# Modulation chunks in groups that share one PSUM region, first jobs in pairs, and down products dealt among up products

### Which function is being tuned?

```python
def modulation(cond, w, b, dtype):
    m = jax.nn.silu(cond.astype(F32)) @ w.astype(F32) + b.astype(F32)
    return [a[:, None, :].astype(dtype) for a in jnp.split(m, 6, axis=-1)]
...
def conv_ffn(h, rows, cols, w_up, conv_w, conv_b, w_down):
    bsz, n, _ = h.shape
    u = (h @ w_up).reshape(bsz, rows, cols, 2 * D_FF)
    u = lax.conv_general_dilated(u, conv_w[:, :, None, :].astype(u.dtype), window_strides=(1, 1),
                                 padding='SAME', dimension_numbers=('NHWC', 'HWIO', 'NHWC'),
                                 feature_group_count=2 * D_FF) + conv_b
    a, v = jnp.split(u, 2, axis=-1)
    return (jax.nn.silu(a) * v).reshape(bsz, n, D_FF) @ w_down
...
def trunk_layer(x, cond, i, p, rows, cols, cache):
    sh1, sc1, gt1, sh2, sc2, gt2 = modulation(cond, p['ada_w'][i], p['ada_b'][i], x.dtype)
    h = rms_norm(x, p['norm1'][i]) * (1 + sc1) + sh1
...
    x = x + gt1 * y.astype(x.dtype)
    h = rms_norm(x, p['norm2'][i]) * (1 + sc2) + sh2
    f = conv_ffn(h, rows, cols, p['ffn_w_up'][i], p['ffn_conv_w'][i], p['ffn_conv_b'][i], p['ffn_w_down'][i])
    x = x + gt2 * f.astype(x.dtype)
```

### What does the change do?

- The 48 chunks per layer go in one group of eight (ahead of the MLP's first job) and groups of four (layer 0: the last 8 of its own 48 in the first group, and twelve groups of four for the next layer). A group's chunks accumulate into one PSUM region: chunk c is placed two rows further by a shifted window of the condition matrix. One copy, one selecting product and one add serve the group.
- The first two jobs after a norm go through the eight steps together, in the MLP and in both projecting mixers.
- The second down product (4 pairs) is dealt, two jobs after each of up pairs 14 to 17; VectorE takes some down results inside a convolution; slots and the order of their release follow from a table.
- The pooling boxes are stored without their empty rows and lie elsewhere, so that the fourth layer's are loaded during the third layer's last down products.

```diff
+DOWNS = [(0, 8), (8, 4), (12, 6), (18, 4)]
+RUN_STARTS, RUN_ENDS = (0, 10), (9, 21)
+DOWNS_AFTER = {9: [(0, o) for o in range(8)], 21: [(2, o) for o in range(8)] + [(3, o) for o in range(8)]}
+for p in range(14, 18):
+    DOWNS_AFTER[p] = [(1, 2 * (p - 14)), (1, 2 * (p - 14) + 1)]
+TAKEN_INSIDE = {9: {7: 0}, 21: {5: 0, 9: 1}} | {p: {4: 0, 7: 1} for p in range(14, 18)}
...
+        slots += [2 * (p % 2), 2 * (p % 2) + 1]
+        for d, o in DOWNS_AFTER.get(p, []):
+            jobs.append(("down", *DOWNS[d], o))
+            slots.append(o % SLOTS if d == 3 else 2 * ((p + 1) % 2) + o % 2)
...
+GROUP, FIRST_GROUP = 4, 8
+def ffn_groups(layer):
+    if layer + 1 == DEPTH:
+        return {}
+    groups = {0: (0, START_MODS, FIRST_GROUP) if layer == 0 else (layer + 1, 0, FIRST_GROUP)}
+    places = (4, 8, 12, 16, 20, 24, 28, 32, 36, 52, 56, 60) if layer == 0 else (4, 10, 16, 20, 28, 32, 36, 52, 56, 60)
+    for i, q in enumerate(places):
+        groups[q] = (layer + 1, CHUNKS_MOD - GROUP * (len(places) - i), GROUP)
+    return groups
...
+            def first_pair(n, outs, h_at):
+                for k in range(KT):
+                    pe.wait_ge(h_ready, h_at + k + 1)
+                    wk = slice(k * P, (k + 1) * P)
+                    for i, ps in enumerate(outs):
+                        j, r = (n + i) % SLOTS, TILE_OF_JOB[n + i] % RAW
+                        if k == 0:
+                            pe.wait_ge(lo_done, n + i + 1)
+                        for u, (w, h) in enumerate(((w_hi[j], h_hi), (w_hi[j], h_lo), (w_lo[r], h_hi))):
+                            for c0, c1 in HALVES:
+                                mm = nc.tensor.matmul(ps[:, c0:c1], w[:, wk], h[:, k, c0:c1], start=(k == 0 and u == 0),
+                                                      stop=(k == KT - 1 and u == 2), skip_group_check=True)
+                        if k == KT - 1:
+                            mm.then_inc(job_done, 1)
...
-            def partial_sums(out, weights):
+            def partial_sums(out, weights, chunk=0, chunks=1):
...
-                        mm = nc.tensor.matmul(out[32 * g:32 * g + 32], cond[:, kt, :], weights(kt), start=(step == 0),
-                                              stop=(step == KT // GROUPS - 1), skip_group_check=True)
+                        c0 = kt * (P // GROUPS) + COND_AT - 2 * chunk
+                        mm = nc.tensor.matmul(out[32 * g:32 * g + 32], cond[:, c0:c0 + P // GROUPS], weights(kt),
+                                              start=(step == 0 and chunk == 0),
+                                              stop=(step == KT // GROUPS - 1 and chunk == chunks - 1), skip_group_check=True)
...
+            def mod_group(ps, m):
+                size = MOD_GROUPS[m][3]
+                for chunk in range(size):
+                    t = TILE_OF_MOD[FIRST_CHUNK[m] + chunk]
+                    pe.wait_ge(raw_landed[t % RAW], 16 * (t // RAW + 1))
+                    partial_sums(ps[:, MOD_AT:MOD_AT + P], lambda kt: w_raw[t % RAW][:, kt * P:(kt + 1) * P],
+                                 chunk, size).then_inc(mod_used, 1)
...
+            def sum_rows(ps, m):
+                pe.wait_ge(mod_copied, START_BATCHES + m + 1)
+                size = 2 * MOD_GROUPS[m][3]
+                nc.tensor.matmul(ps[:, 0:size], mod_rows[m % 2][:, 0:P], pick[:, 0:size], start=True,
+                                 stop=True).then_inc(mod_summed, 1)
...
                     if place == 0:
+                        if m is not None:
+                            mod_group(acc[3], m)
                         pe.wait_ge(sqrt_done, 2 * layer + 2)
-                    mod_part(n, m, before)
...
+                    pe.wait_ge(job_used, first["up", layer] + slot_free(place))
+                    if before is not None:
+                        sum_rows(acc[slot], before)
+                    if place and m is not None:
+                        mod_group(acc[slot], m)
+                    if place == 1:
+                        first_pair(n - 1, result[0:2], KT * split_norms[2 * layer + 1])
...
+            def pool_constants(layer, n, groups):
+                act.wait_ge(job_done, n)
+                for g in groups:
+                    act.dma_start(box[g][:], box_kept[g]).then_inc(mixer_landed, 16)
...
                     for step, (dy, dx) in enumerate([("p", -1), ("p", 1)] + taps):
...
+                        if step in downs:
+                            take_down(*downs[step])
```

More of the change, by code:

```diff
@@ L41 @@
 RING_G = 10
[L43 to L48, removed]
+SLOTS = 4
+DOWNS = [(0, 8), (8, 4), (12, 6), (18, 4)]
+LOW_PAIRS, LAST_DOWN = DOWNS[2][0], DOWNS[3][0]
+RUN_STARTS, RUN_ENDS = (0, 10), (9, 21)
[3 more added lines that the diff above has]
+TAKEN_INSIDE = {9: {7: 0}, 21: {5: 0, 9: 1}} | {p: {4: 0, 7: 1} for p in range(14, 18)}
+FINISH_AFTER = 2
 RANGES = [(0, N_SAMPLE, 0), (N_SAMPLE, T, 1)]
@@ L65 @@
 GROUPS = 4
+COND_AT = 16
 START_BATCHES = 10
@@ L77, in rows_reached, with box_columns @@
     return max(0, ROWS_OF_TILE * i - w + 1), min(ROWS, ROWS_OF_TILE * i + ROWS_OF_TILE + w)
-def ffn_jobs():
[L82 to L96, removed]
+def box_columns():
+    columns, sizes = [], []
+    for g in range(len(POOL_WINDOWS)):
+        at, starts = 0, []
+        for i in range(POOL_TILES):
+            r0, r1 = rows_reached(g, i)
+            starts.append(at)
+            at += (r1 - r0) * GRID_W
+        columns.append(starts + [at])
+        sizes.append(at + N_PROMPT)
+    return columns, sizes
@@ new lines @@
+BOX_AT, BOX_SIZE = box_columns()
+assert sum(BOX_SIZE[:3]) <= KT * T and BOX_SIZE[3] <= 6 * T and 4 * 2 * 256 <= 6 * T
+def ffn_jobs():
+    jobs, slots = [], []
+    for p in range(NPAIR):
+        jobs += [("up", p, 1, p), ("up", p, 1, NPAIR + p)]
+        slots += [2 * (p % 2), 2 * (p % 2) + 1]
+        for d, o in DOWNS_AFTER.get(p, []):
+            jobs.append(("down", *DOWNS[d], o))
+            slots.append(o % SLOTS if d == 3 else 2 * ((p + 1) % 2) + o % 2)
+    return jobs, slots
+FFN, FFN_SLOT = ffn_jobs()
@@ new lines, in release_order @@
+def release_order():
+    order, inside = [], set()
+    for q, (what, p, _, index) in enumerate(FFN):
+        if what == "up" and index >= NPAIR:
+            early = [q + 1 + i for _, i in sorted(TAKEN_INSIDE.get(p, {}).items())]
+            order += early + [q - 1, q]
+            inside.update(early)
+        elif what == "down" and q not in inside:
+            order.append(q)
+    return {q: i + 1 for i, q in enumerate(order)}
+RELEASED = release_order()
+assert sorted(RELEASED) == list(range(len(FFN)))
@@ new lines, in slot_free @@
+def slot_free(q):
+    before = [r for r in range(q) if FFN_SLOT[r] == FFN_SLOT[q]]
+    return RELEASED[before[-1]] if before else 0
+GROUP, FIRST_GROUP = 4, 8
[7 more added lines that the diff above has]
+    return groups
@@ L110, in tile_plan @@
             plan += [("diff_out", layer, o, KT) for _ in range(2) for o in range(KT)]
-        mods = ffn_mods(layer)
+        groups = ffn_groups(layer)
         for q, (what, p0, count, index) in enumerate(FFN):
-            if q in mods:
-                plan.append(("mod", *mods[q], KT))
+            of, c0, size = groups.get(q, (0, 0, 0))
+            plan += [("mod", of, c0 + i, KT) for i in range(min(size, GROUP))]
             plan.append((what, layer, index, KT) if what == "up" else (what, layer, (p0, count, index), count))
+            if q == 1 and 0 in groups:
+                of, c0, size = groups[0]
+                plan += [("mod", of, c0 + i, KT) for i in range(GROUP, size)]
     return plan
@@ L123 @@
 TILE_OF_MOD = [t for t, (what, *_) in enumerate(RING) if what == "mod"]
-MODS = [(layer, c) for what, layer, c, _ in RING if what == "mod"]
 NJOBS = len(TILE_OF_JOB)
+MOD_GROUPS = [(q, *ffn_groups(layer)[q]) for layer in range(DEPTH) for q in sorted(ffn_groups(layer))]
+FIRST_CHUNK = [sum(size for _, _, _, size in MOD_GROUPS[:i]) for i in range(len(MOD_GROUPS))]
 def weight_columns():
@@ L143, in rounded_at @@
 def rounded_at():
+    free, n, ready = [], 0, 0
+    first_up = [next(n for n, t in enumerate(TILE_OF_JOB) if RING[t][:2] == ("up", layer)) for layer in range(DEPTH)]
+    used_at = [first_up[layer] + q for layer in range(DEPTH) for q in sorted(ffn_groups(layer))
+               for _ in range(ffn_groups(layer)[q][2])]
+    for what, *_ in RING:
+        if what == "mod":
+            ready = max(ready, used_at[len(free) - n])
+        else:
+            n += 1
+            ready = max(ready, n)
+        free.append(ready)
     at = [[] for _ in range(NJOBS)]
     for n, t in enumerate(TILE_OF_JOB):
-        q = next(q for q in range(NJOBS) if (TILE_OF_JOB[q - 1] if q else -1) >= t - RAW)
-        at[max(q, n - (SLOTS - 1))].append(n)
+        at[max(free[t - RAW] if t >= RAW else 0, n - (SLOTS - 1), 0)].append(n)
     return at
@@ L325, in trunk @@
         for layer in range(DEPTH):
```

(145 more changed lines are left out.)

77 lines of the change are left out of this document (31 added, 46 removed).

### Where does the old version spend its time?

One profiled execution on the slowest core, in us unless ns is written; L12 is line 12 of the kernel. 1 busy time (PEld: TensorE's weight loads), 2 busy tenths in 40 slices (PEclk: granted clock), 3 DMA queues, 4 the chain that ended last, 5 costly groups with the idle time before them and its releaser, 6 DMA issues.

```text
span 3325.2 us, 53017 instructions
## 1 busy us (share of the span) xinstructions
PE 3063.4 (92%) x22264; PEld 2919.5 (88%) x22264; DVE 2121.1 (64%) x3870; ACT 1026.0 (31%) x1655; POOL 854.9 (26%) x404
## 2 busy tenths in 40 slices
PE   5899999979999989999989888889999996999997
PEld 3699998979999979999988777779999995999997
DVE  5476384557777768548545666757737554784854
ACT  2333232232222233223222333433323223332322
POOL 0133223322222223232332111122322330333332
PEclk8999999989999999999999999999999998999999
DMA  8333334311111233333331111123333332122222
GB/s 333 136 137 127 140 138 143 103 60 55 56 56 50 81 111 132 135 128 122 116 108 53 42 37 42 51 95 137 127 139 128 115 108 89 67 77 77 77 94 78
DMA packets 98158, 340.81 MB, mean 102 GB/s; under 512 B 11520, under 2 KB 19968, under 8 KB 97152
## 3 DMA queue, kind: packets, MB, share of 16 engines
q1 hardware_dynamic: 87408, 316.07, 27.5%
q10 hardware_dynamic: 10512, 21.34, 1.8%
HBM read 327.40 MB, written 9.96 MB: 101 GB/s over the span
## 4 chain that ended last, share of the span: by engine, by line
PE 79%; DVE 15%; ACT 3%; issue 2%; DMA 1%; SPq 0%; ACTq 0%; DVEq 0%
PE acc L453 52%; PE acc L470 6%; PE acc L739 4%; PE acc L496 3%; PE acc L437 3%; PE acc L485 2%; PE acc L667 2%; DVE ffn_acc_v L1719 2%; PE acc L559 1%; DVE ffn_acc_a L1719 1%; DVE ffn_sq L1269 1%; DVE hgrn_qs L1489 1%; DVE h_lo L1293 1%; DVE ffn_rstd L1257 1%; DVE diff_prob L1637 1%
## 5 line engine op out<-in xcount | busy, mean ns | idle before, releaser
L429 POOL TENSOR_TENSOR w_lo<-w_raw,w_hi 128x1024 fp32r<-128x1024 f32 (+2 forms) x400 | 854.7, 2143 | 2440.5 <-ACT w_hi L902 2440.4
L453 PE MATMUL acc<-h_hi,w_hi 128*128 128x320 f32 x2816 | 662.2, 317 | 40.1 <-DVE h_lo L1293 39.9
L453 PE MATMUL acc<-h_hi,w_lo 128*128 128x320 f32 x2816 | 645.1, 310 | 0.0
L453 PE MATMUL acc<-h_lo,w_hi 128*128 128x320 f32 x2816 | 644.8, 310 | 0.0
L1719 DVE SCALAR_TENSOR_TENSOR ffn_acc_v<-acc,ffn_conv,ffn_acc_v 128x441 f32<-128x441 f32 (+3 forms) x880 | 542.2, 616 | 92.2 <-ACT ffn_acc_v L1207 92.2
L1719 DVE SCALAR_TENSOR_TENSOR ffn_acc_a<-acc,ffn_conv,ffn_acc_a 128x441 f32<-128x441 f32 (+3 forms) x880 | 543.4, 617 | 49.3 <-ACT ffn_acc_a L1207 40.2
L902 ACT ACTIVATE w_hi<-w_raw 128x1024 fp32r<-128x1024 f32 (+2 forms) x400 | 372.0, 934 | 542.5 <-DMA w_raw<-in_wall 247.1
L453 PEld LDWEIGHTS acc<-h_hi,w_hi 128*128 128x128 f32 x2816 | 467.9, 189 | 72.8 <-issue 52.4
L453 PEld LDWEIGHTS acc<-h_lo,w_hi 128*128 128x128 f32 x2816 | 474.3, 189 | 0.0
L453 PEld LDWEIGHTS acc<-h_hi,w_lo 128*128 128x128 f32 x2816 | 473.7, 189 | 0.0
L453 PE MATMUL acc<-g_hi,w_hi 128*128 128x320 f32 x1408 | 330.3, 316 | 25.2 <-DVE ffn_acc_a L1719 25.0
(11 more groups left out here) (235 smaller groups left out, 4175.5 us busy)
## 6 DMA issues: line engine op xcount, KB each, us to landing
w_raw<-in_wall SPq DMA_DIRECT2D x552, 512.0 KB, 3.5
w_start<-in_wall SPq DMA_DIRECT2D x40, 512.0 KB, 10.9
box_kept<-box ACTq DMA_DIRECT2D x1, 5120.0 KB, 21.2
box<-box_kept ACTq DMA_DIRECT2D x1, 5120.0 KB, 16.2
x<-in_x SPq DMA_DIRECT2D x1, 2560.0 KB, 11.1
out_y<-pool_h SPq DMA_DIRECT2D x8, 320.0 KB, 2.3
pool_w<-in_pool_w ACTq DMA_DIRECT2D x2, 1024.0 KB, 4.8
pool_inv<-in_inv ACTq DMA_DIRECT2D x1, 1280.0 KB, 6.0
```

The source lines that it names most:

```text
L429: nc.gpsimd.tensor_tensor(w_lo[t % RAW][:, at], w_raw[t % RAW][:, at], w_hi[n % SLOTS][:, at].bitcast(F32), ALU.subtract).then_inc(lo_done, 1)
L453: mm = nc.tensor.matmul(result[j][:, c0:c1], w[:, wk], h[:, c0:c1], start=(k == 0 and u == 0), stop=(k == nk - 1 and u == 2), skip_group_c ...
```

### How fast was the old version?

| | before |
|---|---|
| median of 3 runs (lowest to highest) | 3327.85 us (3324.61 to 3327.88) |
| profiled execution, its own time / its span | 3326.99 us / 3325.2 us |
| PE busy | 3063.4 us (92%) |
| DVE busy | 2121.1 us (64%) |
| ACT busy | 1026.0 us (31%) |
| POOL busy | 854.9 us (26%) |
| MLP of layer 0, 130 to 600 us: PE / DVE busy | 453.62 / 302.95 us of 470 |
| MLP of layer 1, 1190 to 1735 us: PE / DVE busy | 521.86 / 343.26 us of 545 |
| MLP of layer 2, 2210 to 2750 us: PE / DVE busy | 518.81 / 341.34 us of 540 |
| MLP of layer 3, 2810 to 3325 us: PE / DVE busy | 480.48 / 346.81 us of 515 |

### What was expected?

TensorE was taken to set the end, busy 96% of the time in the first three layers' gated MLPs. Savings of 23 + 12 + 10 + 33 + 16 + 14 - 5 = 103 us gave 3225 us, 8 in 10 between 3198 and 3256.

### Faster or slower?

The edit saved 3.9% of the run time.

| | before | after |
|---|---|---|
| median (lowest to highest) | 3326.23 us (3321.93 to 3327.88) | 3196.56 us (3192.58 to 3198.18) |
| ratio, 95% interval | | 0.961 (0.9594 to 0.9627) |
| span of the profiled execution | 3325.2 us | 3193.8 us |

Faster by 129.7 us, against 103 us forecast. The page of after: span, engines, and the clock granted to TensorE in 40 slices.

The account below looks back on a forecast made before the run.

Parts of the forecast that it names:

- what the down products' waits for PSUM are worth: MLP down products: dealing them takes perhaps 14 us of the 25.0 us they waited for the convolution's PSUM.
- VectorE would set the pace: Long up runs: VectorE's 12.3 us of taps per pair plus some 2 us gating exceed 14.1 us of matmuls; 5 us back.
- its rival: VectorE stalls inside a convolution for a dealt down product: 7 us at 16 places, 112 us, 3337 us; slower had 0.03.
- Chunks in groups: Between MLP jobs: 117 fewer selecting products 23 us, fewer switches back 12 us, 24 chunks moved into norm pauses 10 us.
- First jobs in pairs: After six norms: two jobs in turn fill the first job's waits for VectorE's steps, 5.5 us each, 33 us.
- The boxes: Fourth layer's pooling: the 17.2 us wait for boxes goes, as they load during the MLP; counted as 16 us.

### Why the prediction fell short

**The step that failed: what the down products' waits for PSUM are worth.** The prediction took 14 us of the 25.0 us in which down products waited for the convolution to give their PSUM slots free, and gave 5 us back because VectorE would set the pace. With the order of down products and the place where their results are taken both put back, the kernel took 3254.3 us instead of 3196.6, 57.7 us more (its four times lie 49 to 67 us above). By the distances of the starts in the traces of before and after, the down products of the four MLPs, with the waits ahead of them, became some 47 us shorter: 13.1 us in layer 0, and 11.7, 11.3 and 11.3 us in the others. So the term is some 47 to 58 us, not 9. This is the largest part of the outcome and the main cause of the miss.

- The row of 25.0 us did not hold all such waits. In the MLP of layer 0 a selecting product stood first in a waiting job, and its wait of 7.8 us was put down to ScalarE's copy of the chunk. That copy came after the activation of the pair, which ScalarE had held 7.48 us for the same convolution. Here the named releaser is the last link, not the cause.
- A wait costs more than its length. Before the 5.44 us wait in layer 1's MLP the granted clock was 1.00, in the 4 us behind it 0.50 (1.2 GHz), with 14 matmuls where 27 go in at full clock (0.147 us apart). In layer 3, which has no chunks, the down products became 11.3 us shorter, 8.1 us of it gaps over 0.5 us and 3.2 us slower matmuls, by the distances of the starts.
- VectorE did not pace the up runs: in after it waits, in each of the 88 pairs, for a step of ScalarE that follows TensorE's job, 263.9 us in all, with the taps unchanged at 617 ns. The prediction added up durations, but the taps overlap: those of 0.67 us start 0.59 us apart.

The lines of before for the first two points, from its timeline and from the windows before and behind the 5.44 us wait (busy us of each engine, then the granted clock):

```profile
504.32 0.74 ACT L1189 ACTIVATE ffn_sil<-ffn_acc_a 128x640 f32<-128x640 f32 x1 [7.48 <-DVE ffn_acc_v L1719]
...
507.59 0.56 PE L503 MATMUL acc<-pick,ffn_hf 128*128 128x2 f32 x2 [7.83 <-ACT ffn_hf L1199]
...
1572.24 0.87 PE L453 MATMUL acc<-g_hi,w_hi 128*128 128x320 f32 x2 [5.44 <-DVE ffn_acc_a L1719]
```

```profile
1560.00:1566.00 6.00, 6.00 (x43) 6.00 (x43) 5.56 (x12) 1.77 (x3) 0.00 (x0) 1.00 0.52 175
1572.00:1576.00 4.00, 3.76 (x14) 3.79 (x15) 2.32 (x6) 2.32 (x4) 0.25 (x1) 0.50 0.00 0
```

**What removed the waits.** Not the order by itself: with the short products in one block, but results still taken inside the running convolution, the kernel took 3204.4 us. Dealt, but with nothing taken inside, it took 3361.4 us, slower than before, with 18 waits of some 7 us. So the price that the prediction set on its rival (16 places of 7 us, 112 us) is real, but the way to it is another: the rival had VectorE stall inside a convolution for a dealt product, and in the trace of after it stood idle before none of the 32 dealt results. The waits come when a result is left until the convolution ends; the change avoids them because VectorE, in order, leaves a convolution of 14 us in its middle to free a slot.

**Chunks in groups: 45 us forecast, right in size.** With the chunks one by one the kernel took 3235.3 us, 38.7 us more. The three MLPs that carry chunks became 48.8 us shorter by grouping, counted between the reciprocals on VectorE that every norm holds (19.0, 15.7 and 14.1 us), partly through a step not counted: a chunk within a group takes 0.47 us, alone 0.58 us. The mixers ahead of two of them became 7.1 us longer, because four chunk tiles stand ahead of the first job's weights in the ring, and ScalarE waits 4.85 us for those weights before the norm's squares.

**First jobs in pairs: 33 us forecast, right.** With the two jobs in turn the kernel took 3229.8 us, 33.2 us more, and each of the six stages that have a pair became 4.7 to 6.8 us longer. The trace of after alone would have said less: in the MLP of layer 1 the two jobs are done 27.0 us after the start of the norm's reciprocal, and in the kernel before 29.2 us after it. There two VectorE steps of the norm grew from 1.02 to 3.17 and 3.03 us while GpSimd made the low halves of two weight tiles; in layer 3, with one tile, one step grew, to 3.12 us. The Trainium skill, "SBUF — State Buffer", section "SBUF: two separate sides", states that a VectorE instruction with two SBUF inputs and a GpSimd one that reads SBUF exclude each other for a whole instruction; the trace agrees, with about 2.1 us lost in each step and 2.44 us the mean of such a GpSimd instruction (128x1024). Moving that rounding behind the norm was not tried.

**The boxes: 16 us forecast, 5.4 us measured.** The prediction let nearly the whole wait of 17.2 us go. The fourth layer's pooling became 62.6 - 57.1 = 5.4 us shorter, by the traces alone. In the kernel before, TensorE's first product there started 15.0 us after the start of the norm's reciprocal, in the kernel after 7.4 us: with the boxes at hand it still waits 8.9 us for the normalized input. Of the 7.5 us won there, 2.1 us were lost again in the first products behind it. A wait that names one releaser is worth at most the distance to the next one. The lines of before, then of after:

```profile
2768.37 4.61 PE L437 MATMUL acc<-pool_w,pool_h 128*128 128x128 f32 x20 [17.19 <-DMA box<-box_kept]
```

```profile
2650.96 4.61 PE L511 MATMUL acc<-pool_w,pool_h 128*128 128x128 f32 x20 [8.94 <-ACT pool_h L1086]
```

**Not counted:** 4.1 us ahead of the first MLP; no run takes them apart.

The three parts undone one at a time give 57.7 + 38.7 + 33.2 = 129.6 us, and the boxes and the start another 9.5 us by the traces, some 10 us more than the measured whole of 129.7 us. Where they lie is not shown. The 57.7 us are the likeliest place: that kernel's four times spread over 18 us, its profiled execution lies 49.9 us above that of after, and its waits are not those of before (7.1 us instead of 5.4 to 5.7 for the longest wait of layers 1 to 3, and 5.0 instead of 2.1 for the last MLP's second). With the 47 us of the traces in its place, the parts add up to some 129 us.

### What carries over to other kernels?

When TensorE waits for a buffer that a long in-order sequence on another engine holds, look for a place inside that sequence where the buffer can be given free: here that was worth 50 us with the order of the work unchanged. Price a wait with the slow matmuls behind it, add up the gaps between matmuls rather than one row of the list of waits, and ask of each wait what would end it next. A group that saves switches also moves its loads ahead of something else; look at what stands behind them in the ring.

### What was not expected of the hardware?

- In the 4 us behind a wait of 5.44 us, and behind one of 7.25 us, the granted clock of TensorE was 0.50. 18 waits of some 7 us, 123.6 us in all, made the kernel 164.8 us slower.
- VectorE steps on SBUF operands took 3.17 us instead of 1.02 us while GpSimd subtracted weight tiles; the taps, which read PSUM, did not: in after, those of 128x441 took 0.67 us both beside GpSimd (170) and without it (534).
- Partial sums of one chunk, 16 matmuls over four row groups, take 0.58 us alone and 0.47 us within a group of four.
